# A hybrid attention, RWKV and mixture-of-experts layer: start of the input projection, gate products and last down matrix reordered

### What is the reference?

```python
h = rms_norm(x, attn_norm_w)
proj = h @ w_in                                   # q|k|v, z (RWKV r|k|v and low-rank downs), two gates
q, k, v, z, gates = split(proj)
attn = sliding_window_attention(q, k, v, sinks)
z = z + (token_shift(z) - z) * shift_mix
...
g = sigmoid(gd) @ g_up                            # gd: 160 columns, g_up: 160 x 1024
y = (group_norm(rwkv7_scan(...)) * ln_w + ln_b + bonus) * g
x = x + (sigmoid(ga) * (attn @ w_branch_a) + sigmoid(gb) * (y @ w_branch_b)) @ w_out
x = x + hierarchical_moe(rms_norm(x, ffn_norm_w)) # 32 experts: (silu(t @ w_gate) * (t @ w_up)) @ w_down
out = rms_norm(x, final_norm_w)
```

### What does the change do?

At the start, the first 2 MB of z weights come as two column halves with an event each, and ScalarE's first two copies wait for one half each; the square root moves behind these copies. TensorE runs units 0 and 1 ahead of the product that spreads the row norms (`norm_rows`), and VectorE's first two splits move ahead of the small vectors. The small vectors' transpose moves from bank 0 to bank 3. In the gate, the 32-row products of two tiles take rows 0 to 31 and 32 to 63, with the weights and the activations laid twice. At the end, four banks are laid, then the first half of the last down matrix runs, then the other three banks are laid, then the second half runs.

```diff
 # SyncE
-            for c in range(4):
+            for n, ev in enumerate(("z_first", "slot_full0")):
+                sp.dma_start(slot(NZ)[:, :, 256 * n:256 * n + 256], cols(Z0 + 256 * n, 0, 256)).then_inc(S(ev), 16)
+            for c in range(1, 4):
                 load(NZ + c, slot(NZ + c), cols(Z0 + 512 * (c // 2), c % 2, 512))
 # GpSimd
+                             (g2w[32:64, :], a["rwkv_g_up"][0, 128:160, :]),
 # TensorE
-            pe.wait_ge(S("ht_done"), 2)
+            pe.wait_ge(S("ht_done"), 4)
             pe.wait_ge(S("vec_in"), 16 * 11)
-            tp(ps[:, 0, 0:NVEC], vrow[0:NVEC, :]).then_inc(S("pro_ps"), 1)
-            pe.wait_ge(S("pro_dve"), 1 + TT)
-            for t in range(TT):
-                last = mm(ps[:, 3, 128 * t:128 * t + 128], C("ones"), diag[:, t, :], start=True, stop=True)
-            last.then_inc(S("pro_ps"), 1)
-            pe.wait_ge(S("pro_dve"), 4)
+            tp(ps[:, 3, 256:256 + NVEC], vrow[0:NVEC, :]).then_inc(S("pro_ps"), 1)
+            def norm_rows():
+                pe.wait_ge(S("pro_dve"), 2 + TT)
+                for t in range(TT):
+                    last = mm(ps[:, 3, 128 * t:128 * t + 128], C("ones"), diag[:, t, :], start=True, stop=True)
+                last.then_inc(S("pro_ps"), 1)
...
-            with pe.Fori(0, 3) as i:
+            for x in range(16):
+                if x in (0, 4):
+                    pe.wait_ge(S("h_lo_done"), 4 + x)
+                if x == 2:
+                    norm_rows()
+                if x == 3:
+                    pe.wait_ge(S("pro_dve"), 5)
+                z_unit(x, 0)
+            with pe.Fori(1, 3) as i:
...
-                for j in range(HJ):
-                    o = ps[:, 4 + j // 2, 256 * (j % 2):256 * (j % 2) + 256]
-                    mm(o, g1w[:, hc + 128 * j:hc + 128 * j + 128], lz[:, 1, :], start=True, stop=False)
-                    last = mm(o, g2w[0:32, hc + 128 * j:hc + 128 * j + 128], lz[0:32, 2, :], start=False, stop=True)
+                for jj in range(2):
+                    o = [ps[:, 4 + b, 256 * jj:256 * jj + 256] for b in range(2)]
+                    for b in range(2):
+                        j = 2 * b + jj
+                        mm(o[b], g1w[:, hc + 128 * j:hc + 128 * j + 128], lz[:, 1, :], start=True, stop=False)
+                    for b in range(2):
+                        j, r = 2 * b + jj, slice(32 * b, 32 * b + 32)
+                        last = mm(o[b], g2w[r, hc + 128 * j:hc + 128 * j + 128], lz[r, 2, :], start=False, stop=True)
...
-                        for nb in (0, 1, 3):
-                            carried(1, nb, nb)
                     landed(3 * j + 2)
                     for k in range(4):
+                        if last_group and j == GE - 1 and k == 2:
+                            for nb in (0, 1, 3):
+                                carried(1, nb, nb)
 # ScalarE
-            act.wait_ge(S("ms_done"), 1)
-            f(rstd[:, 2:4], rstd[:, 2:4], ACT.Sqrt).then_inc(S("rt_done"), 1)
-            act.wait_ge(S("ss_done"), 2)
...
-            z_hi(0, 0)
-            z_hi(1, 0)
+            z_hi(0, 0, True)
+            z_hi(1, 0, True)
+            act.wait_ge(S("ms_done"), 1)
+            f(rstd[:, 2:4], rstd[:, 2:4], ACT.Sqrt).then_inc(S("rt_done"), 1)
             h_split(4)
             h_split(5)
-            z_hi(2, 0)
+            z_hi(2, 0, True)
...
+            f(lz[32:64, 2, :], lz[0:32, 2, :], ACT.Sigmoid).then_inc(S("lora_done"), 1)
 # VectorE: reciprocal, diag, vecT, omm and omka move from here ...
             z_lo(0, 0)
+            z_lo(1, 0)
+            dve.wait_ge(S("rt_done"), 1)
+            step(v.reciprocal(rstd[:, 4:6], rstd[:, 2:4]))
+            ...
             dve.wait_ge(S("pro_ps"), 3)
             v.tensor_copy(rbc[:, :], ps[:, 3, 0:TOK]).then_inc(S("pro_dve"), 1)
             dve.wait_ge(S("pro_dve"), 5)
             h_out(4)
-            z_lo(1, 0)
             h_out(5)
             h_rest(4)
             h_rest(5)
             z_lo(2, 0)
```

More of the change, by code:

```diff
@@ L469, in _ @@
                              (wua[64:128, :], a["rwkv_a_up"][0]), (g1w[:, :], a["rwkv_g_up"][0, 0:128, :]),
-                             (g2w[0:32, :], a["rwkv_g_up"][0, 128:160, :]), (w0row[0:1, :], a["rwkv_w0"]),
+                             (g2w[0:32, :], a["rwkv_g_up"][0, 128:160, :]), (g2w[32:64, :], a["rwkv_g_up"][0, 128:160, :]), (w0row[0:1, :], a["rwkv_w0"]),
                              (rbias[:, 0:4], a["router_group_b"][0].partition_broadcast(P)),
@@ L549, in unit, with z_unit @@
                 return last
-            with pe.Fori(0, 3) as i:
+            def z_unit(x, i):
+                b, h, c = x // 8, x // 4 % 2, x % 4
+                pe.wait_ge(S("w_lo"), i * 16 + (x + 1))
+                unit(x % 4, ps[:, 4 * b + c, :], range(8 * h, 8 * h + 8), h == 0, h == 1).then_inc(S("w_used"), 1)
+            for x in range(16):
[7 more added lines that the diff above has]
+            with pe.Fori(1, 3) as i:
                 for x in range(16):
-                    b, h, c = x // 8, x // 4 % 2, x % 4
                     if x % 8 == 0:
[L557 to L564, removed]
+                        pe.wait_ge(S("zs_done"), i * 8 + (1 + 4 * (x // 8)))
+                    z_unit(x, i)
             for x in range(UQ):
@@ L681, in _ @@
             quads = [(cp, ci, j) for ci in range(2) for j in range(4) for cp in range(2)]
-            pe.wait_ge(S("lora_done"), 3)
-            pe.wait_ge(S("small_in"), 16 * 8)
+            pe.wait_ge(S("lora_done"), 4)
+            pe.wait_ge(S("small_in"), 16 * 9)
             pe.wait_ge(S("const_in"), 16)
@@ L1209, in z_out, with z_hi @@
                   scale=omm[:, bass.ds(i * 8 + 3 + c, 1)]).then_inc(S("za_done"), 1)
-            def z_hi(x, i):
+            def z_hi(x, i, first=False):
                 n, src = z_piece(x)
-                if x % 4 == 0:
+                if x % 4 == 0 and not (first and x == 0) or first and x == 2:
                     act.wait_ge(S(f"slot_full{n % RING}"), i * 16 + 16 * (n // RING + 1))
+                elif first and x == 0:
+                    act.wait_ge(S("z_first"), 16)
                 act.wait_ge(S("w_used"), i * 16 + (x + 1))
                 f(pieces(x % 4)[0].rearrange("p (k n) -> p k n", k=8), src, ACT.Copy).then_inc(S("w_hi"), 1)
-            z_hi(0, 0)
-            z_hi(1, 0)
+            z_hi(0, 0, True)
+            z_hi(1, 0, True)
+            act.wait_ge(S("ms_done"), 1)
+            f(rstd[:, 2:4], rstd[:, 2:4], ACT.Sqrt).then_inc(S("rt_done"), 1)
             h_split(4)
             h_split(5)
-            z_hi(2, 0)
+            z_hi(2, 0, True)
             h_split(6)
@@ L1544, in _ @@
             h_rest(3)
[L1545 to L1555, removed]
             def z_add(e, i):
@@ L1592, in _ @@
             z_lo(0, 0)
+            z_lo(1, 0)
+            dve.wait_ge(S("rt_done"), 1)
+            step(v.reciprocal(rstd[:, 4:6], rstd[:, 2:4]))
+            for t in range(TT):
+                v.tensor_scalar(diag[:, t, :], C("ident"), rstd[:, 4 + t:5 + t], None, ALU.mult).then_inc(S("pro_dve"), 1)
+            dve.wait_ge(S("pro_ps"), 2)
+            step(v.tensor_copy(vecT[:, 16:NVEC], ps[:, 3, 256 + 16:256 + NVEC]))
+            step(v.tensor_scalar(omm[:, :], vec("mix", 0, 27), -1.0, 1.0, ALU.mult, ALU.add))
+            v.tensor_scalar(omka[:, :], vec("k_a", 0, 8), -1.0, 1.0, ALU.mult, ALU.add).then_inc(S("pro_dve"), 1)
+            dve.sem_inc(S("zs_done"), 5)
+            dve.sem_inc(S("z_done"), 4)
             dve.wait_ge(S("pro_ps"), 3)
@@ L1617, in qk_out @@
                 dve.wait_ge(S("qk_rest"), c + 1)
-                v.tensor_tensor(o, ps[:, c % 8, 0:TOK], o, ALU.add).then_inc(S("qk_sum"), 1)
-                dve.wait_ge(S("qk_sum"), c + 1)
+                v.tensor_tensor(o, ps[:, c % 8, 0:TOK], o, ALU.add).then_inc(S("z_sum"), 1)
+                dve.wait_ge(S("z_sum"), 24 + c + 1)
                 if c < 8:
@@ L1629, in lora_mul @@
                 v.tensor_tensor(zs[0:m, t, :], ps[0:m, 4 + t, 0:TOK], zs[0:m, t, :], ALU.add).then_inc(S("z_sum"), 1)
-                dve.wait_ge(S("z_sum"), 24 + t + 1)
+                dve.wait_ge(S("z_sum"), 24 + 10 + t + 1)
                 v.tensor_tensor(zs[0:m, t, :], zs[0:m, t, :], rbc[0:m, :], ALU.mult).then_inc(S("zs_done"), 1)
@@ L1659, in _ @@
             dve.wait_ge(S("const_in"), 16)
-            dve.wait_ge(S("small_in"), 16 * 8)
+            dve.wait_ge(S("small_in"), 16 * 9)
             for u in range(4):
```

### Where does the old version spend its time?

The page is one execution under the profiler, slowest core; times in us unless marked ns, Lnnn a source line. Parts: engine busy times, 40 slices in busy tenths (PEclk is TensorE's granted clock), DMA queues, the critical chain, the costliest instruction groups (busy, mean ns, idle before and its releaser), DMA issues.

```text
span 1733.4 us, 26074 instructions
## 1 busy us (share of the span) xinstructions
PE 1512.7 (87%) x11424; PEld 903.8 (52%) x11424; DVE 692.5 (40%) x1042; ACT 393.4 (23%) x548; POOL 38.1 (2%) x34
## 2 busy tenths in 40 slices
PE   7999999999999999998987786788876968878776
PEld 6888988455646688885343242333332423333322
DVE  6666553547474666543322232222232322222222
ACT  5554444333142443433000000000000000000001
POOL 1000000001102000000000000000000000000000
PEclk9999999999999999997887888787878887878887
DMA  9654466331130392948999999999999999999993
GB/s 348 236 193 161 140 235 217 114 125 57 58 106 13 125 326 104 381 150 361 422 433 428 426 436 431 432 431 431 432 429 430 434 429 432 432 431 431 431 430 155
DMA packets 80984, 529.28 MB, mean 305 GB/s; under 512 B 7776, under 2 KB 10090, under 8 KB 65290
## 3 DMA queue, kind: packets, MB, share of 16 engines
q1 hardware_dynamic: 76064, 514.50, 72.7%
q0 software_dynamic: 2192, 9.35, 1.5%
q10 hardware_dynamic: 2650, 4.26, 0.6%
HBM read 521.80 MB, written 6.29 MB: 305 GB/s over the span
## 4 chain that ended last, share of the span: by engine, by line
PE 63%; DMA 29%; DVE 4%; ACT 3%; issue 1%; DVEq 0%; SPq 0%; ACTq 0%
DMA ring<-in_expert_w_up 16%; PE ps L914 10%; DMA ring<-in_expert_w_gate 9%; PE ps L1015 8%; PE ps L547 7%; PE ps L1103 6%; PE ps L626 4%; PE ps L1083 4%; PE ps L548 4%; PE ps L608 4%; PE ps L995 4%; DMA arena<-in_expert_w_up 3%; PE ps L510 1%; PE ps L1003 1%; PE ps L817 1%
## 5 line engine op out<-in xcount | busy, mean ns | idle before, releaser
L1981 DVE TENSOR_TENSOR arena<-arena,ps 128x512 f32<-128x512 f32 x248 | 153.8, 682 | 312.5 <-PE ps L1003 312.5
L1015 PE MATMUL ps<-arena 128*32 128x512 f32 x1024 | 147.6, 727 | 84.7 <-DMA arena<-in_expert_w_up 69.8
L547 PE MATMUL ps<-h_both,w_hi 128*128 128x512 f32 x544 | 191.2, 395 | 1.3 <-DVE w_lo L1586 1.3
L1015 PE MATMUL ps<-ring,arena 128*32 128x512 f32 x1024 | 133.1, 667 | 50.6 <-DMA ring<-in_expert_w_up 39.8
L548 PE MATMUL ps<-h_both,w_lo 128*128 128x256 f32 x544 | 153.4, 282 | 0.0
L626 PE MATMUL ps<-ring,arena 128*128 128x512 f32 x320 | 150.5, 606 | 0.7 <-issue 0.7
L1083 PE MATMUL ps<-cst,arena 128*128 128x32 f32 x512 | 125.9, 403 | 15.2 <-ACT arena L1451 15.2
L1083 PEld LDWEIGHTS ps<-cst,arena 128*128 128x128 f32 x512 | 121.9, 328 | 22.8 <-ACT arena L1451 22.8
L1015 PEld LDWEIGHTS ps<-arena 128*32 128x32 f32 x1024 | 34.6, 130 | 187.8 <-issue 82.9
L547 PEld LDWEIGHTS ps<-h_both,w_hi 128*128 128x128 f32 x544 | 103.0, 189 | 24.3 <-DVE w_lo L1586 1.5
L1015 PEld LDWEIGHTS ps<-ring,arena 128*32 128x32 f32 x1024 | 32.9, 120 | 149.7 <-issue 77.0
(11 more groups left out here) (299 smaller groups left out, 1920.9 us busy)
## 6 DMA issues: line engine op xcount, KB each, us to landing
ring<-in_w_in SPq DMA_DIRECT2D x34, 2048.0 KB, 7.9
ring<-in_expert_w_down SPq DMA_DIRECT2D x16, 4096.0 KB, 33.5
ring<-in_expert_w_gate SPq DMA_DIRECT2D x16, 4096.0 KB, 30.1
arena<-in_expert_w_gate SPq DMA_DIRECT2D x15, 4096.0 KB, 29.7
arena<-in_expert_w_up SPq DMA_DIRECT2D x15, 4096.0 KB, 30.0
ring<-in_expert_w_up SPq DMA_DIRECT2D x15, 4096.0 KB, 35.2
arena<-in_expert_w_down SPq DMA_DIRECT2D x8, 4096.0 KB, 32.7
ring<-in_w_out SPq DMA_DIRECT2D x8, 2048.0 KB, 8.3
```

The source lines that it names most:

```text
L547: mm(out, hi[:, 128 * n:128 * n + 128], both(k), start=start and n == 0, stop=False)
L1015: last = mm(ps[32 * c:32 * c + 32, bank, :], XS[:, k, 32 * j:32 * j + 32], w[:, HID * k:HID * k + HID], start=i == 0, stop=i == 3, tile_po ...
L1981: last = v.tensor_tensor(xs, xs, ps[:, banks[nb], :], ALU.add)
```

### What were the times without the change?

| | before |
|---|---|
| time, median of 3 runs | 1738.81 us (1737.25 to 1739.97) |
| profiled execution, its own time | 1735.62 us |
| its span | 1733.4 us |
| TensorE products busy | 1512.7 us (87%) |
| VectorE busy | 692.5 us (40%) |
| ScalarE busy | 393.4 us (23%) |
| memory read, mean rate | 521.80 MB, 305 GB/s |
| chain that ended last | TensorE 63%, DMA 29%, VectorE 4%, ScalarE 3% |

### What was predicted before the run?

Until the expert weights saturate the DMA queue, TensorE and the short chains feeding it were taken to set the pace; 4 us lost less 0.6, about 3.4 us, gave 1742.2 us, range 1737.3 to 1745.6.

### What happened to the run time?

About level: a run takes 0.41% more time than it did.

| | before | after |
|---|---|---|
| time, median of 20 runs each | 1737.53 us (1733.46 to 1743.65) | 1745.54 us (1737.04 to 1750.28) |
| ratio after to before, with its 95% interval | | 1.0041 (1.0031 to 1.0052) |
| span of the profiled execution | 1733.4 us | 1740.2 us |
| TensorE products busy | 1512.7 us | 1510.3 us |
| memory read, mean rate | 521.80 MB, 305 GB/s | 521.93 MB, 304 GB/s |

The change makes the kernel slower by 0.41%, some 7 us. TensorE's sum of busy time hides that; where the time goes is read by setting the same step of both traces side by side.

The account below looks back on a forecast made before the run.

Parts of the forecast that it names:

- The earlier first unit: Start, first z unit: column halves and the later root bring it from 17.88 to about 15.9 us, about 2 us earlier.
- The first units at half clock: Start, TensorE: first units at half clock take 5.3 us, then 2.8 at full clock, so norms come at about 24 us.
- strongest way to the other side: Start: TensorE keeps full clock, norms come by 21.5 us, wait shrinks to the 2 us won; about 1737.5 us.
- The stretch from the copy of the norms to the end of the third split: Start, VectorE: 5.75 us before, 4.5 without the second split, which moves ahead.
- 4 us lost at the start: Start: third unit at about 28 to 29 instead of 25.9 us, fourth 3 to 5 us later; 4 lost.
- idle TensorE may restart at half clock: Start, within the 3 to 5 us delay of the fourth unit: TensorE may resume at half clock after idling; no separate size.
- Time lost at the start should reach the end nearly whole: Whole kernel: until expert weights saturate the DMA queue, time won or lost at the start carries through nearly whole.
- The gate products: Gate, first half: transposes reached at 482.88, normalised y ready at 482.31, so pairing wins only about 0.6 us.
- The end: Last down matrix: it has landed behind 9.09 us of laid banks; three banks change places with products, nothing won.

### Why was the prediction right in its direction and short in its size?

The main cause is the new order at the start: with that alone the kernel took 1.0052 times the time before (1.0032 to 1.0072), with the gate products and the end alone 0.9995 (0.9980 to 1.0010). TensorE makes the product that spreads the row norms only after units 0 and 1, and VectorE, which works in order, waits for it before it can prepare unit 2. TensorE then stands idle for 4.71 us. The idle time itself is nearly paid for by the earlier and faster first units, for unit 2 starts only 0.40 us late; but behind it the clock falls to half, and unit 2 takes 4.46 us instead of 2.78. All three profiles with this idle time show the half clock behind it. With the wait moved behind the preparation the clock stayed at 1.00 there, units 2 and 3 started 3.25 and 1.76 us earlier than in the kernel before, and the ratio fell from 1.0041 to 1.0019.

- The earlier first unit, about 2 us: right. It came 2.46 us earlier, at 15.42 instead of 17.88 us.
- The first units at half clock: wrong. They ran at full clock, so the norms' product came at 21.05 us and not at 24. The prediction had taken the half clock from one profile; with the same old start, the kernel with the gate products and the end alone ran these units at 1.00. Its strongest way to the other side was that TensorE, starting sooner, keeps its full clock and the wait shrinks to the 2 us that were won, for a time of 1737.5 us. That came nearly true up to the start of unit 2, and the kernel was slower all the same, because the half clock had only moved: it came behind the 4.71 us of idle time, at 0.62 and 0.75 in the two windows from 26.0 to 31.5 us.
- The stretch from the copy of the norms to the end of the third split, put at 4.5 us: right. It took 4.6 us (21.69 to 26.31).
- The term "4 us lost at the start": mis-sized. The third unit was to start 2 to 3 us late and the fourth 3 to 5; they started 0.40 and 2.08 us late. The prediction's remark within this term, that idle TensorE may restart at half clock, came true and makes up 1.68 of the 2.08 us. In the profiled execution the attention ends 2.07 us late, in that of the start alone 3.3 us.
- "Time lost at the start should reach the end nearly whole": this step failed. The loss grew on the way, from 2.1 to 8.3 us over the RWKV part in the profile of the change, from 3.3 to 11.5 with the start alone. There TensorE runs at half clock in stretches that the kernel before ran at full clock: 0.57 against 1.00 in the 8 us about 390, with the engine busy throughout. Of the 6.2 us, 3.2 arise there and 1.6 about 501 us, in the next such stretch. Behind that, in the part that is bound by the weight stream (the DMA engines are at nine tenths or more from the twentieth of the 40 slices on, about 823 us, and not from the eighteenth), a little came back; the end is 6.8 us late. The prediction had no term for this. It forecast a loss of 3.4 us where the ratio gives 7.1, and that it came so near was luck: its term for the start, 4 us, was too large by nearly 2.
- The gate products, 0.6 us won: right in size. The lateness falls from 6.0 us ahead of them (483.15 against 477.14) to 5.5 behind them (500.60 against 495.09), and TensorE waits 1.06 us for the normalised y, which bounds what pairing can win. That two products in different row groups, bands of 32 rows of TensorE's array, overlap is in the Trainium skill, page "TensorE: Matmul & The Clock Gate", section "Part 3: Packing small matmuls — row/col tiling"; the trace agrees, with four instructions in 0.70 us where two took 0.69.
- The end, nothing won: right. The tail took 13.2 us against 12.7, at a granted clock of 0.77 in both; with it and the gate products alone the time did not move.

What stays open is how much of the average loss is lateness and how much half clock in the RWKV part, and why the kernels with the changed start are slow so regularly. Nor is it shown why the change with the wait moved stays 3.3 us (0.5 to 5.9) above the kernel before; in its one profile about as much was lost to a slower pace of the z and q products at full clock, which two other kernels' profiles have too. Of the 67 executions of the kernel before that were timed in all, 54 lie below 1741 us; of the 26 with the changed start (20 of the change, 6 of the start alone), one does. The clock granted over whole executions does not settle it: its mean is 0.893 over the 20 of the change and 0.893 over the twelve with the gate products and the end alone, whose medians are 1745.5 and 1737.6 us. The half clock about 390 us is not bound to the changed start: a kernel with the start as before met it in an execution of 1745.51 us, and two kernels that reached one step at 378.27 (the change, with the wait moved) and 378.28 us (the kernel before, with six pairs of products added) went on at full clock in one and at 0.60 in the other. The Trainium skill, page "TensorE: Matmul & The Clock Gate", says in its section "What's actually happening" that the window which the clock gate watches runs freely and does not start anew with the kernel, so that one kernel can meet it differently from run to run. These two traces, with the same products at that step, agree; the rule alone does not say why the long executions gather on the kernels with the changed start.

### What carries over to other kernels?

When a step is moved behind other work on one engine, look at every engine that waits for it in order: what stood behind that wait is delayed too, here the preparation of the third unit by a product that it does not need. Count what such a wait costs beyond its idle time: here the idle time was nearly paid for, and the half clock behind it was not. A loss at the start need not reach the end as it is; where a stage of small products follows, its price depends on the clock that they get, so take a single profile's difference there as one draw. Compare two traces by the lateness of the same step along the kernel, which puts a loss at its place at once.

### What did the runs show of the hardware?

TensorE lost its clock while the profile shows it busy in every microsecond. After the change it was busy for 4.50 of 4.50 us from 384.0 to 388.5 us, at a granted clock of 1.00, with products of 64 rows and of one row from 384.15 us on; from 388 to 396 us the granted clock was 0.57, with 8.00 of 8 us busy. Such products alone do not bring it about: with the norms copied late the same ones, as busy, kept 1.00.

The same stream of products has two paces at full clock. From 40 to 140 us the kernel before, and then the kernel with gate products and end alone, which has the same code there:

```profile
L547 PE MATMUL ps<-h_both,w_hi 128*128 128x512 f32 x289 | 100.2, 391 | 0.0
```

```profile
L547 PE MATMUL ps<-h_both,w_hi 128*128 128x512 f32 x284 | 100.4, 399 | 0.0
```

With 289 products against 284 in 100 us, the second loses some 1.7%, about 3 us over the z and q stages, with no idle time and a granted clock of 1.00 in both. In all, three of the eight profiles have the slower pace, with 284 products each: this one, that of the norms copied late, and that of the change with five pairs added. The first two had no half clock at the start, but the third had (0.64 from 23 to 32 us), so the pace is not bound to that; what sets it was not tried.
